# A rotated loop over expert blocks on TensorE, and the small tile first in the last stage

### Which function is being tuned?

```python
def hier_moe(h, w_grp, b_grp, w_exp, b_exp, we_gate, we_up, we_down):
    ...                                   # e_id, e_w: two experts for each row, with their weights
    def expert_block(args):
        xb, e = args
        return (jax.nn.silu(xb @ we_gate[e]) * (xb @ we_up[e])) @ we_down[e]
    y_buf = lax.map(expert_block, (x_buf.reshape(n_blocks, MOE_BLOCK, D), blk_e)).reshape(P, D)
    return jax.ops.segment_sum(y_buf * w_buf[:, None].astype(y_buf.dtype), tok_buf, num_segments=N)

    ff = hier_moe(hf, ...)                # in trunk_layer; 32 experts of 1024 x 512, f32
    x = layer_norm(ALPHA * x + g2 * ff, p['ln2_g'], p['ln2_b'])
```

### What was edited?

Each pass of TensorE's loop now starts its own block, finishes the block before and turns its own product; before, it turned its own product, started the next block behind a second test, and finished its own. Blocks 0 and 1 are done by a copy of the body ahead of the loop, and the loop's tests are moved by two blocks. The last block's down product stands behind the loop, in one of two copies chosen by two numbers of the plan. The order of the products is as before. Then 22 instead of 36 idle products follow (`ident` by `ident`). `LAST_ORDER`, by which all engines go through the tiles in the last stage, puts the tile of 8 rows first instead of last.

```diff
-LAST_ORDER = (0, 1, 2, 3, 4)
+LAST_ORDER = (4, 0, 1, 2, 3)
...
             def two_blocks(i):
                 for j in range(2):
                     with pe.If(n > i * 2 + j):
+                        start_block(i, j)
+                        if j == 1:
+                            finish(i, 0)
+                        elif not isinstance(i, int):
+                            finish(i - 1, 1)
                         load_key(i * 2 + (j + 1), 1 - j)
                         turn_act(i, j)
-                        with pe.If(n > i * 2 + (j + 1)):
-                            start_block(i + j, 1 - j)
-                        finish(i, j)
 
             pe.reg_mov(keys[1], SLOT_KEYS)
             load_key(0, 0)
             pe.wait_ge(xg_in[0], 16)
             transpose_rows(0)
-            start_block(0, 0)
+            two_blocks(0)
             with pe.Fori(0, NBLK // 2 // RUN) as run:
-                with pe.If(n > run * (2 * RUN)):
+                with pe.If(n > run * (2 * RUN) + 2):
                     with pe.Fori(0, RUN) as step:
-                        two_blocks(run * RUN + step)
+                        two_blocks(run * RUN + step + 1)
             pe.wait_ge(blocks_ready, 2)
+            last = [pe.value_load(plan[0:1, at:at + 1], min_val=0, max_val=NBLK // 2) for at in (N_EVEN, N_ODD)]
+            with pe.If(last[0] == last[1]):
+                finish(last[1] - 1, 1)
+            with pe.If(last[0] > last[1]):
+                finish(last[0] - 1, 0)
 
-            for _ in range(36):
+            for _ in range(22):
                 pe.matmul(ps[:, 7, 0:P], ident[:], ident[:], start=True, stop=True)
```

### Where does the old version spend its time?

How to read it: one execution, slowest core, us unless ns; L and a number is a source line. 1 busy time by engine, 2 the same in 40 slices (tenths; PEclk the granted TensorE clock), 3 DMA queues, 4 the chain that set the end, 5 groups by cost and what they waited for, 6 DMA issues and landing times.

```text
span 1272.7 us, 23629 instructions
## 1 busy us (share of the span) xinstructions
PE 1057.7 (83%) x8702; PEld 726.7 (57%) x8703; DVE 415.9 (33%) x734; ACT 286.3 (22%) x524; POOL 143.3 (11%) x294
## 2 busy tenths in 40 slices
PE   4899999999999999999999867788887555556765
PEld 2687878754666788888845644444544223333442
DVE  4416476152454433436565620111111000000006
ACT  2347283050211401100032211212221111111103
POOL 0100000000000000000010022323333111112210
PEclk9999999999999999999999888999999777778888
DMA  9745432301636211333250865999999999999954
GB/s 362 239 162 199 147 124 70 145 1 68 199 116 198 100 66 67 132 132 149 78 211 33 339 266 220 417 423 402 409 422 423 423 423 424 425 426 424 424 204 165
DMA packets 70283, 307.32 MB, mean 241 GB/s; under 512 B 8278, under 2 KB 17703, under 8 KB 52148
## 3 DMA queue, kind: packets, MB, share of 16 engines
q1 hardware_dynamic: 64970, 296.14, 59.3%
q0 software_dynamic: 5152, 10.18, 2.3%
q10 hardware_dynamic: 108, 0.26, 0.1%
HBM read 295.20 MB, written 15.47 MB: 244 GB/s over the span
## 4 chain that ended last, share of the span: by engine, by line
PE 63%; DMA 20%; DVE 6%; issue 5%; SPq 5%; ACT 2%; DVEq 0%; POOL 0%; POOLq 0%; ACTq 0%
PE ps L1949 18%; DMA mem<-in_we_up 17%; PE ps L1840 13%; PE ps L2220 10%; PE ps L2152 4%; PE ps L2023 4%; PE ps L2229 4%; SPq L549 2%; PE ps L2048 1%; PE ps L2212 1%; DMA mem<-in_state_gla 1%; PE ps L2278 1%; SPq L563 1%; DMA mem<-in_w_mod 1%; PE ps L2069 1%
## 5 line engine op out<-in xcount | busy, mean ns | idle before, releaser
L2220 PE MATMUL ps<-mem 128*32 128x256 f32 x3008 | 212.9, 445 | 121.9 <-DMA mem<-in_we_up 93.4
L2220 PEld LDWEIGHTS ps<-mem 128*32 128x32 f32 x3008 | 125.0, 128 | 193.7 <-issue 164.5
L1949 PE MATMUL ps<-mem 128*128 128x260 f32 x1008 | 223.1, 383 | 3.0 <-PE ps L1949 2.1
L1840 PE MATMUL ps<-mem 128*128 128x260 f32 (+1 forms) x928 | 212.8, 387 | 5.0 <-ACTq L949 2.9
L1949 PEld LDWEIGHTS ps<-mem 128*128 128x128 f32 x1008 | 190.7, 190 | 35.0 <-issue 5.9
L1840 PEld LDWEIGHTS ps<-mem 128*128 128x128 f32 (+1 forms) x928 | 172.2, 188 | 42.0 <-issue 9.0
L1761 DVE TENSOR_TENSOR mem<-mem,ps 64x256 f32<-64x256 f32 x47 | 19.9, 423 | 385.2 <-ACT mem L1124 385.2
L2229 PE MATMUL ps<-mem 128*32 128x256 f32 x1504 | 90.9, 382 | 3.7 <-issue 2.2
L822 POOL DMA_INDIRECT pair_scratch<-mem x47 | 47.9, 1019 | 326.0 <-DVE mem L1754 326.0
L1134 ACT ACTIVATE mem<-mem 128x256 f32<-128x256 f32 x47 | 28.2, 600 | 167.9 <-POOL mem L818 167.9
L2229 PEld LDWEIGHTS ps<-mem 128*32 128x32 f32 x1504 | 44.5, 109 | 36.1 <-issue 12.3
(11 more groups left out here) (334 smaller groups left out, 992.5 us busy)
## 6 DMA issues: line engine op xcount, KB each, us to landing
mem<-in_we_gate SPq DMA_DIRECT2D x32, 2048.0 KB, 24.2
mem<-in_we_up SPq DMA_DIRECT2D x32, 2048.0 KB, 28.8
mem<-in_we_down SPq DMA_DIRECT2D x32, 2048.0 KB, 26.6
mem<-in_w_in SPq DMA_DIRECT2D x14, 2048.0 KB, 8.3
mem<-in_w_mod SPq DMA_DIRECT2D x8, 2048.0 KB, 9.0
mem<-in_w_mod SPq DMA_DIRECT2D x8, 1024.0 KB, 19.4
out<-mem SPq DMA_DIRECT2D x13, 512.0 KB, 5.3
mem<-v_scratch SPq DMA_DIRECT2D x8, 512.0 KB, 4.3
```

The lines of the kernel that those rows point to most:

```text
L1840: ins = pe.matmul(out[0:m, h, 0:HALF], w[:, k, col:col + m], src[:, k, h * HALF:(h + 1) * HALF], start=(k == 0), stop=(k == KD - 1))
L1949: ins = pe.matmul(product_bank(s, b)[:, j, :], lhs[:, k, j * P:(j + 1) * P], rhs[:, k, :], start=(opens and k == 0), stop=(k == 3), skip_g ...
L2220: ins = pe.matmul(ps[CAP * q:CAP * q + CAP, 2 + j, 0:QD], xT[j][:, k, :], w[:, k, (q % 2) * QD:(q % 2 + 1) * QD], start=(k == 0), stop=(k ...
```

### How long did it take before?

| what | before |
|---|---|
| median of 3 runs | 1275.1 us (1274.48 to 1276.2) |
| profiled execution, its own time | 1274.48 us |
| its span in the trace | 1272.7 us |
| PE (TensorE matmul) busy | 1057.7 us (83%) |
| DVE (VectorE) busy | 415.9 us (33%) |
| ACT (ScalarE) busy | 286.3 us (22%) |
| POOL (GpSimd) busy | 143.3 us (11%) |
| DMA | 307.32 MB, mean 241 GB/s |
| granted TensorE clock, mean | 0.934 |

### What happened to the run time?

New time over old: 1.0062, so slower.

The change made the kernel slower: 1283.07 us median (1280.93 to 1287.01) against 1276.2 us (1274.48 to 1279.31) for the kernel before, a ratio of 1.0062 with a 95% interval of 1.0044 to 1.0082, that is 5.6 to 10.5 us. The medians are of five executions each; the ratio is taken over more of them (30 of the kernel after, median 1283.76 us). The profiled execution of the kernel after has a span of 1279.1 us, 6.4 us more than before. The first gate and up product starts at 742.85 us after and 742.75 before, so all of it arises behind that point.

What follows compares the result with a forecast made beforehand. The prediction took weight traffic to bound the loop from about 785 to 1218 us; -1.0 + 2.5 + 2.5 - 2.9 gave +1.1 us, put at +0.5 for possibly hidden fetch: 1275.6 us, within 1271.3 to 1280.0.

Steps and rivals of the forecast that it cites:

- +1.5 us in the loop's start: Start of TensorE's expert loop: -1.0 us for tests removed in some three blocks, +2.5 us for issue gaps in new code.
- +2.5 us at its exit: Behind the last turn: loop exit ahead of the last down product, with empty step, value loads, tests and new code, +2.5 us.
- -2.9 us in the last stage: Last stage, 8-row tile first: -4.4 us of VectorE work, about 0.3 us back for its load, +1.2 us for the store.
- new code to fetch: At the loop's exit: fetching new code, counted within the +2.5 us; half of the fetch may hide under weight-queue slack.
- VectorE's work under the load: Last stage: the 8-row tile's VectorE work moves under the loads of the first large tile, -4.4 us.
- the larger last store: End of the kernel: the last store is 512 KB instead of 32 KB, at most 3.6 us against 2.2, +1.2 us.
- the delay of the first large tile: Last stage: about 0.3 us comes back as the small tile's load goes ahead.
- a test less: Each block's inner test removed: worth nothing from about 785 us, about 0.3 us for each of three blocks before, -1.0 us.
- copied code at its start: Copy of two blocks ahead of the loop makes the body new code for blocks 2 and 3: issue gaps, +2.5 us.
- The strongest way to the other side: Copied code arrives without a stall, exit costs only 1 us, reordered tiles win: about 1271.5 us; faster given 0.29.

### Why was the prediction wrong?

The forecast was 1275.6 us within 1271.3 to 1280.0, from +1.5 us in the loop's start, +2.5 us at its exit and -2.9 us in the last stage, +1.1 us together and put at +0.5 us. The kernel took 1283.07 us, 7 us more than the kernel before.

**The main cause is the exit of the loop: the last down product now stands behind it, and TensorE sat idle for 8.47 us before that product where it had waited 1.07 us for ScalarE.** From 1228.1 us on no other engine works either: VectorE's last result, the scatter, the load back and the whole last stage hang on that product. With the rotated loop alone, old tile order and old warm-up, the gap was 8.44 us and the kernel 0.28% slower (0.08 to 0.49%). That is less than the 0.62% (0.44 to 0.82%) of the whole change, which the spread of the executions leaves open; in the two traces the stretch from the last transposes to the end is equally long, 56.8 us, against 47.5 in the kernel before. With the product written straight behind the loop, without tests, value loads and copies, and the new tile order kept, the gap was 3.48 us and the loss was gone (ratio to before 0.9995, 0.9978 to 1.0012).

**The step that failed most is the size of the exit.** The prediction named it and gave it +2.5 us, from the 1.13 us that the exit showed before the warm-up in the kernel before. It measured +7.4 us of gap and, as TensorE's clock had fallen to 1.2 GHz in it, +1.7 us of a down product that took 3.64 us instead of 1.93; the turn ahead of it came 0.8 us sooner, so that the exit cost 8.3 us in all. The gap need not be the only reason for the slow product: with nothing changed but the tile order, it took 3.44 us at the lower clock behind a gap of 1.07 us. The parts of the gap, by taking them away one by one: 3.5 us for the way out of the loop, 1.3 us for the two value loads, 2.8 us for the branch for an odd last block, which these inputs do not take, and about 0.9 us that is left over for the other tests and jumps. The prediction had counted new code to fetch, but not code that is only jumped over. One packet of instructions of about 16 KB was moved inside the gap, and none inside it once that branch was gone. The Trainium skill, in Runtime: NRT & Kernel Launch, section Instruction fetch mechanics, states that a taken branch to code outside the pages at hand forces a DMA fetch before execution can go on. The packet and the 2.76 us agree with it. These parts are differences of one trace each. Why the way out of the loop took 3.5 us and not about 1.1 is not settled; its empty step is new, and it was not tried without. The 1.13 us may also have been the wrong measure: in the kernel before, the exit stood behind a down product of 1.93 us and could have run in part beside it. No run shows that.

**The warm-up and the tile order were judged without the clock.** The prediction took -2.9 us for the small tile first. Two of its three terms were near: VectorE's work under the load gave 4.7 us (4.4 forecast), and the larger last store cost 0.9 us (1.2 forecast, though the 3.6 and 2.2 us that it started from differ by 1.4). But only 0.3 us was charged for the delay of the first large tile, and it came to 4.8 us in the changed kernel (3.8 us sooner at the first sum, 8.6 us longer from there). Without the clock the charge would have done: at full level the sums of two tiles take an estimated 7.2 us, 3.4 more than those of one. With tile order and 22 idle products alone, the clock fell to 1.2 GHz while the small tile was summed, the sums of the first two tiles took 10.7 us instead of about 7.2, and the whole gave 0.6 us in the trace and nothing measurable in time (ratio 0.9990, 0.9969 to 1.0010). It fell as well with all 36 idle products and no gap behind them, so the shorter warm-up is not needed for it. In the changed kernel it fell sooner, about 0.7 us behind the first sum, and those sums took 12.4 us. The last stage as a whole was 1.0 us longer there, not 2.9 shorter.

**The loop went the other way than forecast.** The prediction held that a test less is worth nothing from 785 us on, because DMA was saturated, and charged 1.5 us for copied code at its start. The estimate of 0.3 us a test agrees with what a block became shorter by: the kernel before starts a gate and up product every 7.61 us from 837.24 to 913.33, the changed one every 7.31 us from 837.83 to 896.29. The order inside the block changed too, so the test alone was not measured. The Trainium skill, in Advanced Engine Details and Errata, section Control Flow Timing, gives about 0.11 us for a compare-and-branch; the 0.30 us measured for a block, with one test less and the arithmetic of its bound, decides here. And the saturation was not complete. The prediction read a window of 100 us at 424 GB/s from a later stretch; four windows from the stretch of experts with several blocks, the ones with the deepest dip, say otherwise. The kernel before:

```profile
876.00:880.00 4.00, 4.00 (x73) 2.54 (x66) 0.16 (x1) 1.14 (x3) 1.91 (x5) 1.00 0.91 375
880.00:884.00 4.00, 2.73 (x46) 1.61 (x42) 0.69 (x2) 0.49 (x2) 0.95 (x1) 1.00 0.93 325
```

The kernel after:

```profile
876.00:880.00 4.00, 4.00 (x68) 2.20 (x59) 0.42 (x1) 1.36 (x3) 1.37 (x3) 1.00 1.06 430
880.00:884.00 4.00, 2.56 (x46) 1.81 (x49) 0.42 (x1) 0.28 (x1) 1.79 (x3) 1.00 0.97 414
```

DMA had dips there, to 325 GB/s in the worst window, and with the faster loop most of them are gone: over 863 to 893 us it moved 394 GB/s before and 415 after. Counted from the first gate and up product, the gate load that was issued after 153.0 us was issued after 150.0. That the dips came from slots freed too late by TensorE is read from these numbers and was not tested by itself. From the first to the last gate and up product the loop took 475.2 to 475.9 us in the three traces with the old loop and 472.0 to 473.9 us in four of the five with the new one (476.0 in the fifth, with the value loads ahead of the loop). So the gain of 2.6 us in the profiled pair is more than the three traces with the old loop differ by, but it is a third of what the exit cost. The 1.5 us that the prediction charged at the loop's start was too much as well: slots were freed 0.5 us later there (the gate load of 782.52 us came at 783.17, with a start 0.1 us later).

The strongest way to the other side that was named, reordered tiles that win with an exit of 1 us, about 1271.5 us in all, did not occur in any part: neither was the exit cheap nor did the tiles win.

### What carries over to other kernels?

A rotated loop moves its last stage behind the exit, where there is nothing to hide it: count the exit, its register loads and every copy of code that is jumped over, here 8.5 us for a product of 1.9 us, and keep that tail straight or inside the loop. Even the straight tail only brought the time of the kernel before back. A window of 100 us that shows DMA saturated does not speak for another stretch: look for dips in windows of a few microseconds before saying that TensorE's control is free. When small products are moved to the front of a stage, read the granted clock under them, not only the order of the work.

### What did the runs show of the hardware?

TensorE's granted clock fell from 1.00 to 0.50 under products of 8 by 8 weights with 8 rows in, although the engine was busy without a gap from the first of them on: about 2.2 us behind it with 22 full-size idle products ahead, and also with 36 ahead and no gap at all. The same products at the end of the stage, behind 32 large ones, ran at full clock (1257 to 1261 us of the kernel before). It fell in the gap of 8.4 us too, from 1.00 to 0.50 at about 1228 us, was back at 1.00 under the idle products, and fell again under the first sums. That second fall does not need the small tile: in the rotated loop alone, with the large tile first behind 36 idle products, it was at 0.50 again from 1253 to 1255 us, where in the kernel before the same sums ran at 1.00. And it fell in the old loop with only the tile order changed, under a down product behind gaps of 0.88 and 1.07 us, where the kernel before stayed at 1.00. What tells these cases apart was not tried.

TensorE's gap became 1.3 us shorter when a pair of value loads was moved out of it, where nothing hid them, and 2.8 us shorter when a branch of three unused copies of a product, with its test, was left out; the one packet of code in the gap went with it.
